# The output projection's order on VectorE, and each norm's last tile in two fused operations

## The edit

In the output projection VectorE takes the reciprocal of tile t-1 at the head of step t, no longer at its end; the logits of tile t-3 move behind the statistics of tile t. Behind the loop, TensorE transposes tiles 5 and 6 one after the other, tile 6 into another pair of PSUM banks, before the router products of both; tile 6's router product uses bank 4. In all four norms VectorE alone normalises tile 7, as (x - mean) * gain and then * rstd + bias. The counts of the semaphores follow (`FUSED_ON_DVE` names tile 7 in each norm).

```diff
+        def xt_bank(i, t):
+            return 0 if i in (0, 2) and t == TT - 2 else 6
+        def router_bank(t):
+            return 4 if t == TT - 2 else 5
...
                 mix_transposes(0)
-                for t in range(TT + 3):
+                for t in range(TT):
                     if t + 1 < TT:
                         mix_transposes(t + 1)
                     if t >= 3:
                         token_transposes(2 * l, t - 3)
-                    if t < TT:
-                        products(t)
+                    products(t)
                     if t >= 3:
                         router(l, t - 3)
+                token_transposes(2 * l, TT - 3)
+                token_transposes(2 * l, TT - 2)
+                router(l, TT - 3)
+                router(l, TT - 2)
+                token_transposes(2 * l, TT - 1)
+                router(l, TT - 1)
...
+                token_copies(2 * l, TT - 3)
+                std_and_norm(2 * l, TT - 1)
+                token_copies(2 * l, TT - 2)
+                token_copies(2 * l, TT - 1)
...
-            def last_scale(i):
-
-                t = TT - 1
+            def fused_norm(i, t):
+                n = scaled_by(i, t, True) + 1
                 dve.wait_ge(gb_in, 32 * (i + 1))
-                dve.wait_ge(norm_done, (i + 1) * TT)
-                nc.vector.tensor_tensor(X[:, t], X[:, t], ln_gb[:, 0], ALU.mult).then_inc(last_gmul, 1)
-                dve.wait_ge(last_gmul, i + 1)
-                nc.vector.tensor_tensor(X[:, t], X[:, t], ln_gb[:, 1], ALU.add).then_inc(x_last, 1)
+                dve.wait_ge(mv_done, i * TT + t + 1)
+                nc.vector.scalar_tensor_tensor(out=X[:, t], in0=X[:, t], scalar=mean_var[:, t, 0:1], in1=ln_gb[:, 0],
+                                               op0=ALU.subtract, op1=ALU.mult).then_inc(x_centred, 1)
+                tile_rstd(i, t)
+                dve.wait_ge(rs_done, i * TT + t + 1)
+                dve.wait_ge(x_centred, n)
+                nc.vector.scalar_tensor_tensor(out=X[:, t], in0=X[:, t], scalar=rstd[:, t, 0:1], in1=ln_gb[:, 1],
+                                               op0=ALU.mult, op1=ALU.add).then_inc(x_fused, 1)
...
-                for t in range(TT + 3):
+                for t in range(TT):
+                    if t >= 1:
+                        tile_rstd(i, t - 1)
                     if t >= 3:
                         token_copies(i, t - 3)
-                    if t < TT:
-                        dve.wait_ge(y_ps, l * TT + t + 1)
-                        (residual sum)
+                    dve.wait_ge(y_ps, l * TT + t + 1)
+                    (residual sum)
+                    tile_stats(i, t)
                     if t >= 3:
-                        (logits of t - 3)
-                    if t < TT:
-                        tile_stats(i, t)
-                    if 1 <= t < TT + 1:
-                        tile_rstd(i, t - 1)
-                    if t == TT:
-                        last_scale(i)
+                        logits_out(t - 3)
+                token_copies(i, TT - 3)
+                token_copies(i, TT - 2)
+                fused_norm(i, TT - 1)
+                logits_out(TT - 3)
+                token_copies(i, TT - 1)
+                logits_out(TT - 2)
+                logits_out(TT - 1)
...
-                    if 1 <= t < TT + 1:
+                    if 1 <= t < TT:
                         tile_rstd(i, t - 1)
                     if t == TT:
-                        last_scale(i)
+                        fused_norm(i, TT - 1)
```

More of the change, by code:

```diff
@@ L253, in build @@
         x_ready = sem("x_ready")
-        x_last = sem("x_last_ready")
+        x_fused = sem("x_fused_ready")
         x_shifted = sem("x_shifted_by_dve")
-        last_gmul = sem("last_gmul_done")
+        x_centred = sem("x_centred")
         xt_ps = sem("xt_ps")
@@ L364, in straight, with scaled_by @@
                     step((0, u), u + 1 < TT, 0 <= u < TT, u >= 1)
+        FUSED_ON_DVE = ((7,), (7,), (7,), (7,))
         SHIFT_ON_DVE = (1, 3, 5)
+        def scaled_by(i, t, fused):
+            return sum(1 for j in range(i) for o in range(TT) if (o in FUSED_ON_DVE[j]) == fused) \
+                + sum(1 for o in range(t) if (o in FUSED_ON_DVE[i]) == fused)
         def wait_tokens(eng, i, t):
@@ L371, in wait_tokens, with xt_on_dve @@
                 eng.wait_ge(x_shifted, SHIFT_ON_DVE.index(t) + 1)
[L372 to L375, removed]
-            else:
-                eng.wait_ge(x_last, i + 1)
+            elif i == 3 and t not in FUSED_ON_DVE[i]:
+                eng.wait_ge(x_ready, scaled_by(i, t, False) + 1 - sum(o < t for o in SHIFT_ON_DVE))
+            elif t in FUSED_ON_DVE[i]:
+                eng.wait_ge(x_fused, scaled_by(i, t, True) + 1)
+            else:
+                eng.wait_ge(x_ready, scaled_by(i, t, False) + 1)
+        def xt_bank(i, t):
+            return 0 if i in (0, 2) and t == TT - 2 else 6
+        def xt_on_dve(i, t):
+            return i * TT + t
+        def router_bank(t):
+            return 4 if t == TT - 2 else 5
         def plus(v, k):
@@ L578, in gb_loads @@
                 if i > 0:
-                    sp.wait_ge(x_ready, i * (TT - 1))
-                    sp.wait_ge(x_last, i)
+                    sp.wait_ge(x_ready, scaled_by(i, 0, False))
+                    sp.wait_ge(x_fused, scaled_by(i, 0, True))
                 for c, n in enumerate(names):
@@ L726, in norm_scale @@
                 for t in range(TT):
-                    n = i * (TT - 1) + t + 1
-                    if t < TT - 1:
-                        pool.wait_ge(norm_done, i * TT + t + 1)
+                    n = scaled_by(i, t, False) + 1
+                    if t not in FUSED_ON_DVE[i]:
+                        pool.wait_ge(norm_done, n)
                         nc.gpsimd.tensor_tensor(X[:, t], X[:, t], ln_gb[:, 0], ALU.mult).then_inc(gmul_done, 1)
@@ L1011, in token_transposes @@
                     pe.wait_ge(o_out, LAYER_UNITS[0])
-                if n > 0:
-                    pe.wait_ge(xt_act, n)
-                    pe.wait_ge(xt_dve, n)
+                bank = xt_bank(i, t)
+                if bank == 0:
+                    pe.wait_ge(z_done, n + 1)
+                else:
+                    before_this = t - 1 if i in (0, 2) and t == TT - 1 else t
+                    if i * TT + before_this > 0:
+                        pe.wait_ge(xt_act, i * TT + before_this)
+                        pe.wait_ge(xt_dve, xt_on_dve(i, before_this))
                 for k in range(KT):
-                    last = nc.tensor.transpose(ps[:, 6 + k // 4, (k % 4) * P:(k % 4 + 1) * P], X[:, t, k * P:(k + 1) * P], ident[:])
+                    last = nc.tensor.transpose(ps[:, bank + k // 4, (k % 4) * P:(k % 4 + 1) * P], X[:, t, k * P:(k + 1) * P], ident[:])
                 last.then_inc(xt_ps, 1)
@@ L1020, in router @@
                 pe.wait_ge(xt_act, 2 * l * TT + t + 1)
-                pe.wait_ge(xt_dve, 2 * l * TT + t + 1)
-                if l * TT + t > 0:
-                    pe.wait_ge(r_out, l * TT + t)
+                pe.wait_ge(xt_dve, xt_on_dve(2 * l, t + 1))
+                if l * TT + t > 0 and t != TT - 2:
+                    pe.wait_ge(r_out, l * TT + t - (t == TT - 1))
                 pe.wait_ge(mixt_act, l * TT + min(t + 5, TT))
                 for k in range(KT):
-                    last = mm(ps[:, 5, 256:256 + NR], XT[:, k, t * P:(t + 1) * P], w_router[:, k], k == 0, k == KT - 1)
+                    last = mm(ps[:, router_bank(t), 256:256 + NR], XT[:, k, t * P:(t + 1) * P], w_router[:, k], k == 0, k == KT - 1)
                 last.then_inc(r_ps, 1)
@@ L1169, in token_latents @@
                 pe.wait_ge(xt_act, TT + t + 1)
-                pe.wait_ge(xt_dve, TT + t + 1)
+                pe.wait_ge(xt_dve, xt_on_dve(1, t + 1))
                 for_act(LAT, [(XT[:, k, t * P:(t + 1) * P], w_in_b[:, k, 0:LAT]) for k in range(KT)])
@@ L1380, in std_and_norm @@
                 nc.scalar.activation(std[:, t:t + 1], mean_var[:, t, 1:2], ACT.Sqrt, bias=eps[:, 0:1]).then_inc(sd_done, 1)
-                act.wait_ge(rs_done, n)
-                nc.scalar.activation(X[:, t], X[:, t], ACT.Identity, bias=rstd[:, t, 1:2], scale=rstd[:, t, 0:1]).then_inc(norm_done, 1)
+                if t not in FUSED_ON_DVE[i]:
+                    act.wait_ge(rs_done, n)
+                    nc.scalar.activation(X[:, t], X[:, t], ACT.Identity, bias=rstd[:, t, 1:2], scale=rstd[:, t, 0:1]).then_inc(norm_done, 1)
             def token_copies(i, t):
@@ L1386, in token_copies @@
                 act.wait_ge(xt_ps, n)
-                nc.scalar.copy(XT[:, 0:4, t * P:(t + 1) * P], ps[:, 6].rearrange("p (a b) -> p a b", a=4)).then_inc(xt_act, 1)
+                nc.scalar.copy(XT[:, 0:4, t * P:(t + 1) * P], ps[:, xt_bank(i, t)].rearrange("p (a b) -> p a b", a=4)).then_inc(xt_act, 1)
             def out_projection(l):
@@ L1711, in tile_rstd @@
                 dve.wait_ge(sd_done, i * TT + t + 1)
```

(56 more changed lines are left out.)

## The program it belongs to

```python
def layer_norm(x, g, b):
    xf = x.astype(jnp.float32)
    mu = xf.mean(-1, keepdims=True)
    var = jnp.square(xf - mu).mean(-1, keepdims=True)
    return ((xf - mu) * lax.rsqrt(var + LN_EPS) * g + b).astype(x.dtype)
...
for i in range(DEPTH):
    ...
    y = jnp.concatenate([mix, mo], axis=-1) @ w_out
    x = layer_norm(ALPHA * x + y, ln_mix_g[i], ln_mix_b[i])
    f = hierarchical_moe(x, router_w_grp[i], router_b_grp[i], ...)
    x = layer_norm(ALPHA * x + f, ln_ffn_g[i], ln_ffn_b[i])
```

## The kernel as it stood

| what | value |
|---|---|
| median of 3 runs (lowest to highest) | 2389.68 us (2384.38 to 2389.8) |
| the profiled execution: own time / span | 2381.76 / 2379.9 us |
| busy share PE, VectorE (DVE), ScalarE (ACT), GpSimd (POOL) | 92%, 33%, 19%, 14% |
| mean granted TensorE clock | 0.955 |
| router products of one tile (L839, x16), in the loop of layer 1 / in its end | 1.87 / 3.60 us |
| transposes of one finished tile (L1016, x8), in the loop / in the end | 1.04 / 1.95 us |
| copy of a transposed half tile on VectorE (L1727) | 0.68 us |
| two halves' statistics (L1705) and their combination (L1708) | 1.28 and 0.21 us |
| ScalarE's normalising pass over a tile (L1382) | 1.24 us |
| VectorE's gain and bias of tile 7 in norm 2 (L1720, L1722) | 1.22 and 1.23 us |
| the same in norm 3 | 1.63 and 3.25 us |

### Profiler output for the unedited kernel

How to read it: one execution, slowest core, us unless ns; L and a number is a source line. 1 busy time by engine, 2 the same in 40 slices (tenths; PEclk the granted TensorE clock), 3 DMA queues, 4 the chain that set the end, 5 groups by cost and what they waited for, 6 DMA issues and landing times. The chain is left out here.

```text
span 2379.9 us, 38275 instructions
## 1 busy us (share of the span) xinstructions
PE 2194.7 (92%) x15591; PEld 1169.8 (49%) x15591; DVE 777.5 (33%) x1715; ACT 457.1 (19%) x930; POOL 338.6 (14%) x398
## 2 busy tenths in 40 slices
PE   8999998886999999999698999899599999999975
PEld 5665757554444444444454666665444444444422
DVE  2133333634121212112724656542431212112215
ACT  0030304321010101001224444431200101011011
POOL 0000000151111111113510000004211111111304
PEclk9999997996999999999799999999699999999997
DMA  9023102434999999997600000021479999999945
GB/s 354 6 70 109 41 1 103 177 125 171 384 399 385 394 388 390 395 380 304 240 21 18 1 1 1 29 96 44 201 276 386 396 391 392 385 379 393 385 174 212
DMA packets 97128, 535.54 MB, mean 225 GB/s; under 512 B 20848, under 2 KB 44688, under 8 KB 72080
## 3 DMA queue, kind: packets, MB, share of 16 engines
q1 hardware_dynamic: 78928, 492.32, 52.9%
q0 software_dynamic: 18112, 41.99, 4.9%
HBM read 511.21 MB, written 41.45 MB: 232 GB/s over the span
## 5 line engine op out<-in xcount | busy, mean ns | idle before, releaser
L839 PE MATMUL banks<-ring,arena 128*32 128x256 f32 (+3 forms) x10464 | 1334.1, 452 | 37.0 <-DMA ring<-in_exp_w_gu 13.6
L839 PEld LDWEIGHTS banks<-ring,arena 128*32 128x32 f32 (+2 forms) x10464 | 564.4, 124 | 751.2 <-issue 611.1
L839 PE MATMUL banks<-ring 128*128 128x512 f32 (+3 forms) x1232 | 342.4, 554 | 4.4 <-issue 3.0
L839 PEld LDWEIGHTS banks<-ring 128*128 128x128 f32 (+2 forms) x1232 | 169.8, 190 | 149.4 <-issue 138.7
L1859 DVE TENSOR_TENSOR arena<-arena,banks 128x384 f32<-128x384 f32 x65 | 36.0, 554 | 609.3 <-ACT arena L1417 599.6
L774 POOL DMA_INDIRECT expert_out<-arena,scatter_idx x64 | 61.3, 959 | 824.1 <-DVE arena L1868 803.9
L1417 ACT ACTIVATE arena<-banks 128x384 f32<-128x384 f32 x65 | 31.9, 491 | 735.1 <-PE banks L839 735.1
L730 POOL TENSOR_TENSOR arena<-arena,ln_gb 128x1024 f32<-128x1024 f32 x28 | 69.4, 2484 | 580.0 <-ACT arena L1382 580.0
L1865 DVE COPY arena<-banks 32x256 f32<-32x256 f32 x130 | 55.3, 426 | 280.0 <-PE banks L839 279.2
L839 PE MATMUL banks<-arena 128*64 128x128 f32 (+5 forms) x1152 | 124.1, 310 | 12.5 <-DMA arena<-in_mem_w_kv 6.4
L839 PEld LDWEIGHTS banks<-arena 128*64 128x64 f32 (+3 forms) x1152 | 109.1, 179 | 28.2 <-issue 14.7
(11 more groups left out here) (183 smaller groups left out, 1508.2 us busy)
## 6 DMA issues: line engine op xcount, KB each, us to landing
ring<-in_exp_w_gu SPq DMA_DIRECT2D x130, 2048.0 KB, 17.2
ring<-in_exp_w_down SPq DMA_DIRECT2D x65, 2048.0 KB, 22.3
ring<-in_x_t SPq DMA_DIRECT2D x6, 2304.0 KB, 16.5
moe_in<-arena POOLq DMA_DIRECT2D x16, 512.0 KB, 3.0
arena<-expert_out SPq DMA_DIRECT2D x16, 512.0 KB, 4.3
ring<-expert_out SPq DMA_DIRECT2D x16, 512.0 KB, 4.3
ring<-in_a_w_in SPq DMA_DIRECT2D x6, 1024.0 KB, 17.9
arena<-in_a_w_in SPq DMA_DIRECT2D x4, 1024.0 KB, 15.8
```

Of the source, the lines that this page charges most:

```text
L839: return nc.tensor.matmul(out, lhsT, rhs, start=start, stop=stop)
```

## On the chip

New time over old: 0.9942, so faster.

The changed kernel takes 2374.82 us (median of 6 runs, 2369.53 to 2379.18), beside 2388.45 us for the kernel before (6 runs, 2384.38 to 2391.02). The ratio is 0.9942, with a 95% interval of 0.9926 to 0.9959: 13.6 us faster, inside the range given (2355 to 2375) at its upper edge, and about half of the 24 to 25 us that were forecast.

A forecast was written before the change was run, and what follows sets the result against it. TensorE was taken to set the pace while tiles pass, then a chain through VectorE, ScalarE, GpSimd and TensorE behind the last tile. Terms -25.6 + 6 - 1.6 - 4 = -25 us gave 2364.5 us, range 2355 to 2375.

The forecast's parts named there:

- The end: Each layer, from the last residual sum to the last logits: about 11.4 us instead of 24.2, gaining 25.6 us in all.
- That TensorE would stay at full rate: Condition in the end: TensorE, kept busy, holds full rate; half rate for the last two products gains about 3.5 us less a layer.
- The loop: TensorE's next transposes get their logits about 1.0 us later, three times a layer: 6 us lost.
- the step that held TensorE at full rate behind it: In the loop, longer stalls dropping TensorE's clock was called unlikely; only 6 us were charged.
- the way to a slower kernel: Longer stalls halve TensorE's clock for three following products a layer, 7 us each: +42 against -25, 2407 us; slower 0.02.
- a stall of 1.61 us: The first tile's wait for GpSimd before the change; products at full rate followed, so a clock drop was called unlikely.
- The first tile's wait: The first tile's wait for GpSimd, 1.61 us, goes; counted as -1.6 us.
- The other two norms: They lose ScalarE's pass and VectorE's pair becomes two shorter operations; GpSimd's tile 6 ends last: 2 us each, 4 in all.

## Afterwards

### Why the prediction was right or wrong

**The cause of the outcome.** The kernel is 13.6 us faster because the two ends of the output projections (each from tile 7's residual sum to the last logits) are 26.0 us shorter (24.18 to 11.20 and 11.19 us), and it is not 26 us faster because the two loops (each from tile 3's residual sum to tile 7's) are 13.9 us longer. In the end the early reciprocals, the late logits and the fused operations together keep TensorE fed; in the loop the late logits make it wait, and its clock falls behind the wait.

**The end: right, on a condition that held by a little luck.** The end was put at 11.4 us, though the pieces named for it add up to 11.0, and it was 11.2; the gain was put at 12.8 us a layer and measured 13.0. That TensorE would stay at full rate was a condition there, and it held: granted clock 1.00 in both ends, 0.60 and 0.57 before. It need not hold: with TensorE's wait for the logits taken away in the loop, and the end as changed, one of the two ends fell to half rate behind its wait of 0.83 us and took 12.65 us. Three parts are each needed: with everything but the early reciprocals an end took 24.4 us, no gain at all; with everything but the fused operations, 14.97 and 14.59 us; with everything but the late logits, 14.99 and 14.28 us. The early reciprocals alone, in the kernel before, gave ends of 21.75 and 20.25 us. TensorE's new order of transposes and router products was not taken out by itself.

**The loop: the mechanism named, its term mis-sized.** The prediction said that TensorE's next transposes would wait about 1.0 us longer for the logits, three times a layer, and charged 6 us. The wait was read well: 1.32 us after, 0.38 before, so 0.94. What failed is the step that held TensorE at full rate behind it. In five of the six steps (a step is the loop's work on one tile) the granted clock was below 1.00 (0.50 directly behind the first wait), and a step in layer 0 grew by 2.5 to 2.6 us, not by 1.0. Of the 13.9 us, 5.6 are waits (6 times 0.94) and 8.2 are clock. With the logits ahead of the statistics again, and all else changed, the loops were back at 94.78 us, as before the change; with only TensorE's wait for the logits taken away and VectorE's order kept, they took 91.5 us, all at clock 1.00. The range of 2355 to 2375 us held by 0.2 us only, at its edge: its width took up the 8 us of the clock, and the 4 us of the two other norms, which no term of the sum had right.

**Why the step looked safe.** The clock going to half was in the prediction, as the way to a slower kernel, and was called unlikely because a stall of 1.61 us in the trace before had been followed by full rate. That stall stood behind 7 us of products 512 columns wide and one tile's transposes of 0.60 us; the waits of 1.32 us stand behind a router product, 36 columns wide, of 1.87 us. So the row that was compared had the idle time but not the work ahead of it. That this difference decides is not shown: 10 of 24 such waits of 1.32 us were followed by full rate too. The fear was also too large: half rate lost 1.5 to 1.7 us in a step of layer 0, not the 7 us of a whole product.

**The first tile's wait: right.** It is gone, 1.6 us, and it came back (1.60 us) when the reciprocals alone were put back at the step's end. The first three steps of layer 0 are 2.5 us shorter; 0.7 of that is the first product at 8.83 us instead of 9.51, where the clock rose earlier; the prediction has no term for it, and over all traces this product took 8.39 to 9.53 us.

**The other two norms: no gain, where 4 us were estimated.** Two shorter operations of VectorE were to replace ScalarE's pass and VectorE's plain pair, with GpSimd's tile 6 ending last. In norm 1, from the last combination of statistics to VectorE's next stage, 30.15 us (1195.02 to 1225.17) became 29.22 (1188.10 to 1217.32), 0.9 less. In the last norm, from the start of the last combination of statistics to the end of the span, 15.75 us (2364.15 to 2379.9) became 16.71 (2352.49 to 2369.2), 1.0 more; over all eight traces it is 15.8 us with the old last norm and 16.7 with the fused one. The fused operations were taken as shorter than the pair they replace, by their length alone; beside GpSimd they took 2.71 and 3.17 us, against 1.63 and 3.25. And GpSimd's tile 6 does not end last: VectorE still owes the bias of tile 5, which took 3.35 us beside GpSimd instead of 1.21 alone and ended 9.7 us behind the start of that combination (9.8 before), 1.1 us behind GpSimd's tile 6. All three of the last stores go out behind it. From there to the end of the span it took 7.1 us, before 5.9; why stays open, and no run undid the fused operations in these two norms alone.

**What else moved.** The stages between the layers and behind them took 2.3 and 1.8 us longer after the change. In the other traces the first of them took 1044.83 to 1051.28 us with edits that do not touch it, and the second 680.12 to 684.90, so this is scatter, but for the norms named above.

### What to carry to other kernels

When work is put in another order on a helper engine, list everything that TensorE waits for and read how the wait of each changes: here one order served the end and hurt the loop. A wait of TensorE has two prices, its length and the clock behind it; take the second from a row with the same work ahead of the wait, not from any stall of about that length. Two fused VectorE operations (1.28 us each here) are no shorter than the plain pair (1.22 and 1.23); what they save is ScalarE's pass, and beside GpSimd's passes in the last norm they grew to 2.71 and 3.17 us and saved nothing.

### What the runs showed of the hardware

- TensorE's granted clock fell from 1.00 to 0.50 (2.4 to 1.2 GHz) at waits of 1.32 us behind a router product of 36 columns, at two waits of 1.07 us behind router products, and at one of the four waits of 0.83 us that stood behind a tile's transposes at full rate. The Trainium skill's page TensorE: Matmul & The Clock Gate, section "Part 1: The HAM clock gate", says that the ratio is one of two, half or full; the traces agree, transposes of one finished tile take 1.04 to 1.09 us or 1.91 to 1.97 us, and values between (1.39, 1.55) hold a change from one to the other.
- The same wait does not always have the same effect. Four of the kernels have the logits behind the statistics and TensorE's wait for them: the changed one, the one before with late logits alone, and the changed one with the reciprocals at the step's end or with the plain last tile. Of the 24 waits of 1.32 us in their profiled executions, 14 came with a fall of the clock and 10 did not, with the same instructions of TensorE on both sides. What decides it stays open.
- GpSimd pays as well: its bias pass over a tile takes 2.35 us alone, and 3.20 us beside VectorE in the last norm.
